# Products on 512 tokens as one matmul of 512 columns in place of two of 256

**Profile.** One profiled execution on the slowest core, in us unless ns is written; L12 is line 12 of the kernel. 1 busy time (PEld: TensorE's weight loads), 2 busy tenths in 40 slices (PEclk: granted clock), 3 DMA queues, 4 the chain that ended last, 5 costly groups with the idle time before them and its releaser, 6 DMA issues.

```text
span 3157.4 us, 60213 instructions
## 1 busy us (share of the span) xinstructions
PE 3058.9 (97%) x24985; PEld 2916.4 (92%) x24985; DVE 2009.9 (64%) x3126; ACT 1691.5 (54%) x2869; POOL 364.3 (12%) x414
## 2 busy tenths in 40 slices
PE   8989999989999999999999999999999999989998
PEld 7888888889999999999889988999999999987998
DVE  5964446868898888753465545753577436676654
ACT  5554335658788877642454455542455424555543
POOL 0000005000200000410012311510015000130000
PEclk9999999989999999999999999999999999999999
DMA  6336877238899999746786411443455335550352
GB/s 234 141 134 247 328 278 252 94 120 315 324 355 349 355 353 346 261 162 233 278 310 216 174 64 58 161 145 106 168 180 196 132 134 178 170 174 3 144 196 87
DMA packets 126165, 643.71 MB, mean 204 GB/s; under 512 B 18013, under 2 KB 37597, under 8 KB 68358
## 3 DMA queue, kind: packets, MB, share of 16 engines
q1 hardware_dynamic: 116096, 620.09, 54.4%
q0 software_dynamic: 3776, 11.51, 1.2%
q10 hardware_dynamic: 6022, 8.26, 0.8%
HBM read 632.38 MB, written 16.81 MB: 206 GB/s over the span
## 4 chain that ended last, share of the span: by engine, by line
PE 82%; DVE 10%; DMA 4%; ACT 3%; issue 1%; POOL 0%; SPq 0%; ACTq 0%; DVEq 0%
PE PS L1107 58%; PE PS L1268 4%; PE PS L1269 4%; PE PS L1270 4%; DVE WL L2065 3%; DVE CONV L2490 3%; PE PS L1500 2%; PE PS L1148 2%; DMA RAW<-in_w_gu 2%; PE PS L1473 1%; PE PS L1487 1%; ACT WH L1616 1%; PE PS L1380 1%; PE PS L1219 1%; PE PS L1374 1%
## 5 line engine op out<-in xcount | busy, mean ns | idle before, releaser
L2065 DVE TENSOR_TENSOR WL<-RAW,WH 128x1024 fp32r<-128x1024 f32 (+1 forms) x1094 | 1278.2, 1174 | 776.1 <-ACT WH L1616 762.0
L1616 ACT ACTIVATE WH<-RAW 128x1024 fp32r<-128x1024 f32 (+1 forms) x1094 | 1087.0, 997 | 778.0 <-PE PS L1107 681.1
L1107 PE MATMUL PS<-UH,WH 128*128 128x256 f32 (+1 forms) x4128 | 1164.6, 288 | 28.3 <-DVE UL L2305 12.4
L1107 PE MATMUL PS<-UL,WH 128*128 128x256 f32 (+1 forms) x4128 | 1151.1, 285 | 0.0
L1107 PE MATMUL PS<-UH,WL 128*128 128x256 f32 (+1 forms) x4128 | 1146.2, 284 | 0.0
L1107 PEld LDWEIGHTS PS<-UH,WH 128*128 128x128 f32 x4128 | 773.9, 190 | 54.9 <-issue 26.2
L1107 PEld LDWEIGHTS PS<-UL,WH 128*128 128x128 f32 x4128 | 776.4, 191 | 0.6
L1107 PEld LDWEIGHTS PS<-UH,WL 128*128 128x128 f32 x4128 | 773.8, 190 | 0.0
L1107 PE MATMUL PS<-HIDH,WH 128*128 128x256 f32 (+1 forms) x1408 | 359.6, 286 | 0.0
L1107 PE MATMUL PS<-HIDL,WH 128*128 128x256 f32 (+1 forms) x1408 | 356.4, 284 | 0.0
L1107 PE MATMUL PS<-HIDH,WL 128*128 128x256 f32 (+1 forms) x1408 | 355.5, 283 | 0.0
(11 more groups left out here) (268 smaller groups left out, 4040.8 us busy)
## 6 DMA issues: line engine op xcount, KB each, us to landing
RAW<-in_w_gu SPq DMA_DIRECT2D x291, 1024.0 KB, 5.2
RAW<-in_w_dn SPq DMA_DIRECT2D x104, 704.0 KB, 4.1
RAW<-in_w_dn SPq DMA_DIRECT2D x44, 1024.0 KB, 6.9
MRAW<-in_w_mod SPq DMA_DIRECT2D x36, 1024.0 KB, 7.4
CB<-in_w_mod SPq DMA_DIRECT2D x36, 1024.0 KB, 7.1
RAW<-in_w_in SPq DMA_DIRECT2D x30, 1024.0 KB, 9.0
RAW<-in_w_na SPq DMA_DIRECT2D x20, 1024.0 KB, 4.8
RAW<-in_w_dn SPq DMA_DIRECT2D x22, 768.0 KB, 6.0
```

Of the source, the lines that this page charges most:

```text
L1107: last = pe.matmul(ps[:, a:b], w, m[:, a:b], start=first and a == 0, stop=final and b == n)
L1616: act.activation(wh, raw, ACT.Copy).then_inc(s_hi, 1)
L2065: dve.tensor_tensor(wl, raw, wh.bitcast(F32), ALU.subtract).then_inc(s_lo, 1)
```

**Old kernel.**

| what | value |
|---|---|
| time, median of 3 | 3154.45 us |
| lowest, highest | 3154.27, 3155.19 us |
| profiled execution, span | 3157.4 us |
| mean granted TensorE clock | 0.984 |
| TensorE matmuls | 3058.9 us busy (97%), 24985 instructions |
| TensorE weight loads | 2916.4 us busy (92%), 24985 instructions |
| VectorE / ScalarE / GpSimd busy | 64% / 54% / 12% |
| share of the chain of waits: PE, DVE, DMA, ACT | 82%, 10%, 4%, 3% |
| share of that chain at L1107 | 58% |

**Computes.**

```python
def swiglu_2(u, w_in, w_out):
    a, v = jnp.split(u @ w_in, 2, axis=-1)
    return (jax.nn.silu(a) * v) @ w_out

def ffn_sublayer(h, shift, scale, gate, w_in, w_out, g, b):
    y = swiglu_2(modulate(h, shift, scale), w_in, w_out)
    return layer_norm_2(ALPHA_2 * h + FFN_RES * gate * y, g, b)

    for i in range(DEPTH):
        ...
        h_lat = ffn_sublayer(h_lat, m_lat[0], m_lat[1], m_lat[2], ffn_w_in[i, 0], ffn_w_out[i, 0], ...)
        h_ctx = ffn_sublayer(h_ctx, m_ctx[0], m_ctx[1], m_ctx[2], ffn_w_in[i, 0], ffn_w_out[i, 0], ...)
        # attention over both streams, and a second ffn_sublayer for each
```

**Modification.** In `piece_product` the loop over two column halves goes, and each of the three matmuls of a product takes all columns of its moving operand. For 256 and 272 tokens the instructions are the same as before; for 512 tokens one matmul of 512 columns stands in place of two of 256 with the same stationary tile.

```diff
                     wh, wl = WH[slot][:, col:col + P], WL[slot][:, col:col + P]
-                    n = mh.shape[1]
-                    halves = [(0, n)] if n < T2 else [(0, SEQ), (SEQ, T2)]
                     for w, m, first, final in ((wh, mh, opens and x == 0, False), (wh, ml, False, False),
                                                (wl, mh, False, closes and x == len(terms) - 1)):
-                        for a, b in halves:
-                            last = pe.matmul(ps[:, a:b], w, m[:, a:b], start=first and a == 0, stop=final and b == n)
+                        last = pe.matmul(ps, w, m, start=first, stop=final)
                 last.then_inc(s_pc, 1)
```

**Predicted.** The prediction took TensorE to bound the kernel where the change acts: 12.5 ns for each of 1272 pairs gives 15.9 us, and 3154.45 - 15.9 = 3138.6, rounded to 3139 us, with a range of 3134 to 3153 us.

**Effect.** About level: a run takes 0.19% less time than it did.

| | before | after |
|---|---|---|
| time, median of 14 runs on the same chips | 3156.78 us | 3151.39 us |
| lowest, highest | 3150.77, 3159.86 us | 3144.73, 3153.18 us |
| profiled execution: its time, its span | -, 3157.4 us | 3153.18 us, 3151.4 us |
| matmuls, weight loads | 24985, 24985 | 23713, 23713 |

The ratio of after to before is 0.9981, with a 95% interval of 0.9973 to 0.9988. On the 3154.45 us that the forecast started from this is 6.0 us less (3.8 to 8.5), where 15.9 us were forecast; the two medians of the table lie 5.4 us apart. The direction was right, the size was not.

A forecast was written before the change was run, and what follows sets the result against it.

The forecast's parts named there:

- TensorE is the limit where the change acts: From 2400 to 2600 us TensorE is busy for all 200 us at 2.4 GHz, 1678 instructions of 119.2 ns each.
- The two engines that split the weights: In the shorter steps on 512 tokens these engines get less time, but were said to have slack; no size given.
- 1272 matmuls and as many weight loads go: In steps on 512 tokens: 480 pairs in ten up or qkv steps, 792 in 24 down steps; no columns go.
- The 12.5 ns left of 119.2 after 256 columns at 2.4 GHz are a fixed cost of one instruction, so 512 columns take 226 ns: Merged pairs on 512 tokens: 226 ns against 238.4, saving 12.5 ns for each of 1272 pairs, 15.9 us.
- the rate is per column: Alternative for the merged pairs: nothing gained, time near 3154 us; chance of a result within 0.2% was 0.15.
- All of it is on the path, as no other engine is near its limit: In the steps on 512 tokens, the whole 15.9 us saved on TensorE was to shorten the kernel.
- A long matmul that streams as plain fp32 does (222 ns for 256 more columns) would make it slower: Merged pairs cost 103 ns more each, 131 us in all, ending near 3285 us; slower by over 0.2%: 0.06.

**Why the forecast of 15.9 us came out as 6.0.**

The main cause of the measured gain: a matmul of 512 columns in fp32r starts about 232 ns after the one before it, and two of 256 columns take 238 ns, so one merged pair gives back 6 to 7 ns. Over the 1272 pairs the wide steps became 8.1 us shorter in the trace, where 12.5 ns for each pair and 15.9 us were forecast. The traces suggest that one stage gave 2.0 us of that back, which would leave 6.1, and 6.0 (3.8 to 8.5) were measured; that the two agree so closely is partly luck, as stages without the change scatter by several us from one execution to the next.

- **TensorE is the limit where the change acts.** Right: there it is busy without a gap before and after, and the steps got shorter by 6.3 ns for each pair, about what the matmuls save. The two engines that split the weights kept up, as the forecast said.
- **1272 matmuls and as many weight loads go.** Right: 24985 became 23713.
- **The 12.5 ns left of 119.2 after 256 columns at 2.4 GHz are a fixed cost of one instruction, so 512 columns take 226 ns.** This is the step that failed. Blocks of matmuls by width, run in a quiet stretch behind the kernel, took 146.6 ns at 320 columns, 175.7 at 384, 204.4 at 448 and 231.2 at 512: 0.441 ns for each column and not 0.417, with about 5.5 ns for each matmul. Of the 12.5 ns at 256 columns some 6 to 7 thus belong to the columns and stay when two matmuls become one. The forecast had this case as "the rate is per column" and gave it no gain at all; the truth lies half way. The rows it used could not tell: 256 and 272 columns differ by 16 columns, on which the two slopes differ by 0.4 ns, with starts printed to 10 ns. And single distances are no better guide, as they repeat in a pattern from 114 to 125 ns around the mean.
- **All of it is on the path, as no other engine is near its limit.** By the traces wrong for one stage, where a DMA transfer and the clock come in and not an engine. In the first feed-forward stage of the second block the wide steps are 1.7 us shorter, and the rest of the stage is 2.0 us longer (1.9 to 2.0), both in the changed kernel and in the same kernel with extra matmuls at its end. TensorE arrives sooner at a product whose 1 MB tile is still in transfer: in this part of the stage it waits 3.8 us in place of 3.3, which is 0.5 us, and behind a stand of 2.13 us the granted clock fell to a mean of 0.70 for 5 us, a part of them at 1.2 GHz, and 0.96 for the next 5, which together cost 1.7 us of full speed; before, it stood for 1.47 us and kept 2.4 GHz. With only half of these tiles loaded, the change was worth 2.5 us from the wide steps to the end of that stage in place of nothing; with the change undone in that stage alone this stretch took 298.67 us, against 298.70 with it. These are single executions. The times agree with it and do not prove it: with half tiles the change was worth 8.45 us in the medians in place of 5.4, and undone in that stage alone it left 3150.63 us (0.9980, 0.9971 to 0.9989), where all of it has 0.9981, but the intervals also allow that nothing was given back.
- **A long matmul that streams as plain fp32 does (222 ns for 256 more columns) would make it slower.** It did not happen: 256 more columns cost 113 ns.

The Trainium skill, in "TensorE: Matmul & The Clock Gate", section "Back-to-back issue gap", gives N / 2.4 + 2.5 ns for an isolated matmul of N columns at the full clock. The bf16 blocks agree with it (56.0, 109.2 and 215.8 ns at 128, 256 and 512 columns); the fp32r blocks do not (119.0 and 231.2 ns), and here the measurement decides. By that formula an estimate for a merged pair is a gain of 2.5 ns, less than half of the 6 to 7 measured in fp32r.

How the clock comes into it is less settled than the wait. The stage has two waits for such tiles. At the first, TensorE stood 1.47 us before and 1.55 with the change undone in this stage, and the clock stayed; it stood 2.13 us in the changed kernel and 1.89 in the same kernel with extra matmuls at its end, and the clock fell in both. At the second wait it stood 2.0 us in the kernel with the change undone in this stage, and the clock stayed. So the longer first stand and the fall go together in four traces of four, but the length of the stand alone does not decide it, and why was not tried.

**What to carry to other kernels.**

Before a cost is called fixed per instruction, fit it to two widths far apart, or time a block of each width in a quiet stretch: two widths that lie 6% apart cannot tell a fixed cost from a rate. Merging instructions saves only the part that does not grow with their size, here about half of what stood above one column per cycle. And where TensorE has to meet a transfer on the way, time saved ahead of it can be lost there, in the wait and in a fall of the clock behind it: look through the waits of each stage for the ones on DMA, even small ones, before counting a saving in full.

**What the runs showed of the hardware.**

- fp32r matmuls back to back, each with a weight load of 128x128, cost 0.441 ns per column and some 5.5 ns each from 320 to 512 columns, and 119.0 ns at 256, 0.6 ns above that line; bf16 cost one cycle of 2.4 GHz per column and 2.5 ns (109.2 and 215.8 ns).
- Below 256 columns fp32r has a floor: 110.9 ns at 128 columns and 112.1 at 192, where bf16 takes 56.0 at 128. Cutting a product in pieces narrower than 256 columns would thus cost far more than merging two gives: by these blocks two of 128 columns take 222 ns where one of 256 takes 119. The Trainium skill, in "TensorE: Matmul & The Clock Gate", section "LDWEIGHTS (loading the stationary operand)", has columns / 1.2 ns for a weight load, by which an estimate for 128 columns is 107 ns. The fp32r floor lies near that; the bf16 blocks, with a weight load for every matmul too, took 56.0 ns, well under it. That the floor is the weight load was not shown.
- The distances hardly depend on what VectorE and ScalarE do: 119.0 ns at 256 columns and 231.2 at 512 in the quiet stretch, 119.1 and 232.3 within the kernel. They do depend a little on which tile is the moving operand: with the tiles of the hidden activations 120.1 ns at 256 columns and 233.4 at 512, with those of the inputs 119.0 and 231.2. The values do not make this difference: in the quiet stretch the hidden tiles held copies of the inputs, and within the changed kernel, with their own values, they show 120.0 and 233.3 ns.
